# Moving weight low parts off GpSimd, adding value caches by DMA and turning the B queries sooner, in a hybrid attention layer

### What does this kernel compute?

```python
xn = rms_norm(x, norm_g)
h = xn @ w_in
qa, ka, va, ua, qi, ki, wi, qb, kb, vb, ub, ga, gb = split(h)
qa = rope(rms_norm(qa, q_norm_g)); ka = rope(rms_norm(ka, k_norm_g))
qi = rope(qi); ki = rope(rms_norm(ki, idx_k_norm_g))
ka, va, ki, kb, vb = [concat(cache, new) ...]       # sample only
# A: top-k keys by sum_h relu(qi.ki) * wi, then softmax(qa.ka) over them, times va
# B: stick-breaking: a = sigmoid(z) * prod_{later keys} sigmoid(-z), z = qb.kb, times vb
ya = (oa * silu(ua)) @ w_a_out; yb = (ob * silu(ub)) @ w_b_out
y = x + (sigmoid(ga) * ya + sigmoid(gb) * yb) @ w_o
```

### What was edited?

GpSimd makes no low parts: VectorE makes all of them. The caches of va and vb are added by a GpSimd-issued DMA that accumulates into the tiles, instead of a load and a GpSimd addition; va's goes out after head 6 of the B attention. The loads of ck_b and ck_a stand later in the queue of transfers. The B queries are turned right behind the A queries. On VectorE the rotation of the A keys comes after the split of vb's second half, and the splits of va's two units come later (behind the first and third fill of vb's second half).

```diff
--- before.py
+++ after.py
@@ -71,9 +71,6 @@
 AHEAD = 2
 PARTS = 2
 
-LOW_BY_POOL_AT_KEYS = [(U[("vb", 1)], 0), (U[("vb", 1)], 1), (U[("va", 0)], 0)]
-LOW_BY_POOL_AT_MIX = [(U[("wo0", 0)], 0), (U[("wo1", 0)], 0), (U[("wo1", 1)], 1)]
-LOW_BY_POOL = LOW_BY_POOL_AT_KEYS + LOW_BY_POOL_AT_MIX
 
 
 FILLS = [(name, half, j) for name, half in UNITS for j in range(KT if name in KEY_GROUPS else 1)]
@@ -143,8 +140,8 @@
 STEPS += between(fill_steps(("kb", 1), ("ka", 0)),
                  [("nothing",), ("turn_index_keys",), ("turn_index_queries",)] +
                  [("dots", h) for h in range(0, H, 2)] + [("nothing",)])
-STEPS += fill_steps(*UNITS[U[("qa", 0)]:U[("vb", 1)]]) + [("turn_queries",)]
-STEPS += between(fill_steps(("vb", 1)), [("turn_b_queries",)] + [("turn_keys", p) for p in range(3)])
+STEPS += fill_steps(*UNITS[U[("qa", 0)]:U[("vb", 1)]]) + [("turn_queries",), ("turn_b_queries",)]
+STEPS += between(fill_steps(("vb", 1)), [("nothing",)] + [("turn_keys", p) for p in range(3)])
 STEPS += [("turn_keys", 3)]
 STEPS += [("b_slot", t) for t in range(PIPE)]
 STEPS += [("a_slot", 0), ("a_slot", 1), ("turn_b_out",)] + [("a_slot", t) for t in range(2, PIPE)]
@@ -227,8 +224,6 @@
         ck_i = by(CT, sb_at("ck_i", CI, F32, at_cache))
         at_gates = at_cache + 4 * CI
         ck_b = by(PAIRS, sb_at("ck_b", CT * W, F32, at_gates))
-        cv_a = by(CT, sb_at("cv_a", CT * W, F32, at_gates))
-        cv_b = by(CT, sb_at("cv_b", CT * W, F32, at_gates + 4 * CT * W))
         ck_a = by(CT, sb_at("ck_a", CT * W, F32, at_gates + 8 * CT * W))
         gates = sb_at("gates", 2 * D, F32, at_gates)
         y_sb = by(2, sb_at("y_sb", 2 * UC, F32, at_gates + 8 * D))
@@ -301,14 +296,14 @@
         rq = rs[0:QN, KT:KT + 1]
 
 
-        wk_in, const_in, mask_in, xq_in, cache_i_in, cache_b_in, cache_ak_in, cache_av_in = (
-            sem(n) for n in ("wk_in", "const_in", "mask_in", "xq_in", "cache_i_in", "cache_b_in", "cache_ak_in", "cache_av_in"))
+        wk_in, const_in, mask_in, xq_in, cache_i_in, cache_b_in, cache_ak_in = (
+            sem(n) for n in ("wk_in", "const_in", "mask_in", "xq_in", "cache_i_in", "cache_b_in", "cache_ak_in"))
         x_in = [sem(f"x_in{c}") for c in range(KC)]
         first_in = [sem(f"first_in{c}") for c in range(UR)]
         raw_in = [sem(f"raw_in{s}") for s in range(RAW_RING)]
 
-        first_hi, first_lo, w_hi, w_lo, w_lo_pool, wk_hi_done, wk_lo_done, x_hi, x_lo = (
-            sem(n) for n in ("first_hi", "first_lo", "w_hi", "w_lo", "w_lo_pool", "wk_hi_done", "wk_lo_done", "x_hi", "x_lo"))
+        first_hi, first_lo, w_hi, w_lo, wk_hi_done, wk_lo_done, x_hi, x_lo = (
+            sem(n) for n in ("first_hi", "first_lo", "w_hi", "w_lo", "wk_hi_done", "wk_lo_done", "x_hi", "x_lo"))
         fill_done, out_act, out_dve, u_sig = (sem(n) for n in ("fill_done", "out_act", "out_dve", "u_sig"))
         const_ready, gains_ready = sem("const_ready"), sem("gains_ready")
 
@@ -322,7 +317,7 @@
         qi_rows, iqt_done, iqt_hi, iqt_lo = (sem(n) for n in ("qi_rows", "iqt_done", "iqt_hi", "iqt_lo"))
         dot_done, relu_done, acc_done, bias_done = (sem(n) for n in ("dot_done", "relu_done", "acc_done", "bias_done"))
 
-        kb_rows, vb_rows, qbt_done, qbt_hi, qbt_lo = (sem(n) for n in ("kb_rows", "vb_rows", "qbt_done", "qbt_hi", "qbt_lo"))
+        kb_rows, vb_added, qbt_done, qbt_hi, qbt_lo = (sem(n) for n in ("kb_rows", "vb_added", "qbt_done", "qbt_hi", "qbt_lo"))
         kb_hi, kb_lo, kb_moved = (sem(n) for n in ("kb_hi", "kb_lo", "kb_moved"))
         z_done, rest_done, sig_done, scan_done, a_done, at_done, at_out, pv_done, last_key_zero = (
             sem(n) for n in ("z_done", "rest_done", "sig_done", "scan_done", "a_done", "at_done", "at_out", "pv_done",
@@ -332,8 +327,8 @@
         k_squared, k_summed, k_rooted, k_scaled, k_gained, k_turned, ka_rows = (
             sem(n) for n in ("k_squared", "k_summed", "k_rooted", "k_scaled", "k_gained", "k_turned", "ka_rows"))
         q_squared, q_summed, q_rooted, qa_rows = (sem(n) for n in ("q_squared", "q_summed", "q_rooted", "qa_rows"))
-        va_rows, kat_done, kat_hi, kat_lo, qat_done, qat_hi, qat_lo = (
-            sem(n) for n in ("va_rows", "kat_done", "kat_hi", "kat_lo", "qat_done", "qat_hi", "qat_lo"))
+        va_added, kat_done, kat_hi, kat_lo, qat_done, qat_hi, qat_lo = (
+            sem(n) for n in ("va_added", "kat_done", "kat_hi", "kat_lo", "qat_done", "qat_hi", "qat_lo"))
         lg_done, mx_done, exp_done, pt_done, pt_out, av_done = (
             sem(n) for n in ("lg_done", "mx_done", "exp_done", "pt_done", "pt_out", "av_done"))
         a_gated, oat_done, oa_hi, oa_lo = (sem(n) for n in ("a_gated", "oat_done", "oa_hi", "oa_lo"))
@@ -352,6 +347,11 @@
 
             by_dve = fill[0] in BY_DVE
             eng.wait_ge(out_dve if by_dve else out_act, outs_before(fill, by_dve))
+
+        def wait_values(eng, name):
+
+            wait_out(eng, (name, 1, KT - 1))
+            eng.wait_ge(vb_added if name == "vb" else va_added, 16)
 
         def tokens_out(ap):
             return ap.rearrange("(t p) n -> p t n", p=P)
@@ -382,25 +382,24 @@
             load_cache(ck_i, 0, cache_i_in)
             load_unit(3)
             sp.dma_start(mask[0:QR], masks).then_inc(mask_in, 16)
-            load_cache(ck_b, CI, cache_b_in)
-            load_cache(cv_b, CI + CT * W, cache_b_in)
-            load_cache(ck_a, CI + 2 * CT * W, cache_ak_in)
             load_unit(4)
             for u in range(RAW_RING, len(UNITS)):
                 load_unit(u)
+                if u == U[("kb", 1)] + RAW_RING - 1:
+                    load_cache(ck_b, CI, cache_b_in)
                 if u == U[("kb", 1)] + RAW_RING:
                     sp.wait_ge(ki_rows, 1)
                     sp.dma_start(tokens_out(new_idx_k), ki[:, :, 0:HD]).then_inc(st_ki, 16)
                     sp.wait_ge(kb_rows, 1)
                     sp.dma_start(new_b_k, kbT).then_inc(st_kb, 16)
-                    load_cache(cv_a, CI + 3 * CT * W, cache_av_in)
+                    load_cache(ck_a, CI + 2 * CT * W, cache_ak_in)
                 if u == U[("va", 0)] + RAW_RING:
-                    sp.wait_ge(vb_rows, 1)
+                    wait_values(sp, "vb")
                     sp.dma_start(tokens_out(new_b_v), vb).then_inc(st_vb, 16)
                     sp.wait_ge(ka_rows, 1)
                     sp.dma_start(tokens_out(new_a_k), ka).then_inc(st_ka, 16)
                 if u == U[("gb0", 1)] + RAW_RING:
-                    sp.wait_ge(va_rows, 1)
+                    wait_values(sp, "va")
                     sp.dma_start(tokens_out(new_a_v), va).then_inc(st_va, 16)
                     sp.wait_ge(a_done, H)
                     sp.dma_start(xq_tm[0:QR], x_tm).then_inc(xq_in, 16)
@@ -502,10 +501,7 @@
                     pe.wait_ge(a_gated, 1)
 
             def wait_low(u, part):
-                if (u, part) in LOW_BY_POOL:
-                    pe.wait_ge(w_lo_pool, LOW_BY_POOL.index((u, part)) + 1)
-                else:
-                    pe.wait_ge(w_lo, split_count(u, part) - sum(1 for other in LOW_BY_POOL if other < (u, part)))
+                pe.wait_ge(w_lo, split_count(u, part))
 
             def fill(f):
                 name, half, j = f
@@ -618,7 +614,7 @@
 
             def weigh_b(h):
                 if h == 0:
-                    pe.wait_ge(vb_rows, 1)
+                    wait_values(pe, "vb")
                 pe.wait_ge(at_out, h + 1)
                 weigh(7, vb, h, pv_done)
 
@@ -690,7 +686,7 @@
 
             def weigh_a(h):
                 if h == 0:
-                    pe.wait_ge(va_rows, 1)
+                    wait_values(pe, "va")
                     pe.wait_ge(at_out, H)
                 pe.wait_ge(pt_out, h + 1)
                 weigh(6, va, h, av_done)
@@ -785,7 +781,7 @@
                     act.activation(qb[0:QN], bank[0:QN], ACT.Copy, scale=rq8[0:QN]).then_inc(out_act, 1)
                 elif name[0] == "g":
                     if name == "gb0":
-                        act.wait_ge(va_rows, 1)
+                        wait_values(act, "va")
                     c = (D if name[1] == "a" else 0) + UC * int(name[2])
                     act.activation(gates[0:QN, c:c + UC], bank[0:QN], ACT.Copy, scale=rq).then_inc(out_act, 1)
                 elif name in ("wb0", "wb1"):
@@ -996,8 +992,6 @@
             def w_low(u, parts=range(PARTS)):
                 s = u % RAW_RING
                 for k in parts:
-                    if (u, k) in LOW_BY_POOL:
-                        continue
                     cols = slice(UR * UC // PARTS * k, UR * UC // PARTS * (k + 1))
                     dve.wait_ge(w_hi, split_count(u, k))
                     dve.tensor_tensor(wlo[:, s, cols], raw[:, s, cols], whi[:, u % HI_RING, cols].bitcast(F32),
@@ -1170,6 +1164,8 @@
                 if u is not None:
                     w_low(u, range(PARTS // 2, PARTS))
 
+            LATE_SPLITS = {("ub", 1, 0): ("vb", 1, 0), ("vb", 1, 0): ("vb", 1, 2)}
+
```

(41 more changed lines are left out.)

### What does the profiler show before the change?

The page is one execution under the profiler, slowest core; times in us unless marked ns, Lnnn a source line. Parts: engine busy times, 40 slices in busy tenths (PEclk is TensorE's granted clock), DMA queues, the critical chain, the costliest instruction groups (busy, mean ns, idle before and its releaser), DMA issues.

```text
span 239.9 us, 2977 instructions; the slowest of 8 cores (226.8 to 239.9 us)
## 1 busy us (share of the span) xinstructions
PE 224.7 (94%) x1071; PEld 168.4 (70%) x1071; DVE 184.5 (77%) x256; ACT 145.7 (61%) x218; POOL 83.9 (35%) x57
## 2 busy tenths in 40 slices
PE   7699999999999999999958989999999999699894
PEld 6477767887767877876836868888766676466462
DVE  1499947859379968899996598676889983769972
ACT  4478375343356895728941852554299994999530
POOL 3680412021014589957860062311500000042841
PEclk9988888888888888888875888888999999999999
DMA  7999999208429409608700400392487799988701
GB/s 163 277 331 332 281 379 337 111 3 257 204 59 305 164 10 314 201 0 287 240 1 0 175 0 4 59 351 116 157 262 280 219 278 331 300 328 276 254 1 55
DMA packets 10142, 46.19 MB, mean 193 GB/s; under 512 B 1488, under 2 KB 1744, under 8 KB 5776
## 3 DMA queue, kind: packets, MB, share of 16 engines
q1 hardware_dynamic: 10128, 46.01, 59.4%
HBM read 41.35 MB, written 4.65 MB: 192 GB/s over the span
## 4 chain that ended last, share of the span: by engine, by line
PE 56%; DVE 21%; DMA 9%; ACT 7%; issue 3%; POOL 1%; SPq 1%; DVEq 0%; ACTq 0%; POOLq 0%
PE PS L537 40%; DVE wlo L1003 10%; DMA raw<-in_w_units 5%; DMA x_raw<-in_x_fm 3%; PE PS L447 3%; PE PS L434 3%; PE PS L606 3%; PE PS L582 2%; PE PS L572 2%; ACT whi L735 2%; PE PS L600 1%; DVE rot L1040 1%; POOL sig L1418 1%; DVE rot L1041 1%; ACT kb_odd L884 1%
## 5 line engine op out<-in xcount | busy, mean ns | idle before, releaser
L1003 DVE TENSOR_TENSOR wlo<-raw,whi 128x1024 fp32r<-128x1024 f32 x60 | 77.4, 1330 | 14.2 <-ACT whi L735 13.9
L735 ACT ACTIVATE whi<-raw 128x1024 fp32r<-128x1024 f32 x66 | 65.8, 1049 | 17.3 <-PE PS L537 9.6
L537 PE MATMUL PS<-whi,xhi 128*128 128x512 f32 (+1 forms) x168 | 72.8, 433 | 0.0
L537 PE MATMUL PS<-wlo,xhi 128*128 128x512 f32 (+1 forms) x168 | 71.8, 428 | 0.0
L537 PE MATMUL PS<-whi,xlo 128*128 128x512 f32 (+1 forms) x168 | 71.8, 427 | 0.0
L537 PEld LDWEIGHTS PS<-whi,xlo 128*128 128x128 f32 (+1 forms) x168 | 32.3, 192 | 11.1
L537 PEld LDWEIGHTS PS<-whi,xhi 128*128 128x128 f32 (+1 forms) x168 | 32.5, 193 | 10.9
L537 PEld LDWEIGHTS PS<-wlo,xhi 128*128 128x128 f32 (+1 forms) x168 | 32.5, 193 | 10.3
L1418 POOL TENSOR_TENSOR sig<-sig,rest 74x511 f32<-74x511 f32 x8 | 10.7, 1333 | 34.8 <-DVE rest L1267 34.8
L1358 POOL TENSOR_TENSOR wlo<-raw,whi 128x1024 fp32r<-128x1024 f32 x6 | 16.9, 2838 | 13.8 <-ACT whi L735 13.8
L905 ACT ACTIVATE aT<-PS 128x296 f32<-128x296 f32 x16 | 6.6, 412 | 19.0 <-PE PS L600 19.0
(11 more groups left out here) (207 smaller groups left out, 396.9 us busy)
## 6 DMA issues: line engine op xcount, KB each, us to landing
raw<-in_w_units SPq DMA_DIRECT2D x33, 1024.0 KB, 7.7
x_raw<-in_x_fm SPq DMA_DIRECT2D x8, 293.5 KB, 8.1
raw<-in_w_units SPq DMA_DIRECT2D x4, 256.0 KB, 7.7
out<-kbT SPq DMA_DIRECT2D x1, 1024.0 KB, 7.7
out<-vb SPq DMA_DIRECT2D x1, 1024.0 KB, 10.9
out<-ka SPq DMA_DIRECT2D x1, 1024.0 KB, 12.9
out<-va SPq DMA_DIRECT2D x1, 1024.0 KB, 11.7
ck_b<-in_caches SPq DMA_DIRECT2D x1, 512.0 KB, 17.1
```

Of the source, the lines that this page charges most:

```text
L537: mm = pe.matmul(out, lhsT, rhs, start=((half == 0 or single) and c + a + b == 0), stop=((half == 1 or single) and c == UR - 1 and a == 1) ...
L735: act.activation(whi[:, u % HI_RING, cols], raw[:, u % RAW_RING, cols], ACT.Copy).then_inc(w_hi, 1)
L1003: dve.tensor_tensor(wlo[:, s, cols], raw[:, s, cols], whi[:, u % HI_RING, cols].bitcast(F32), ALU.subtract).then_inc(w_lo, 1)
```

### How long did it take before?

| | before |
|---|---|
| median of 3 runs | 240.71 us (238.99 to 240.81) |
| the profiled execution | 241.87 us |
| its slowest core (3): span | 239.9 us |
| TensorE busy | 224.7 us (94%) |
| VectorE busy | 184.5 us (77%) |
| ScalarE busy | 145.7 us (61%) |
| GpSimd busy | 83.9 us (35%) |
| mean granted clock, cores 0 to 3 / 4 to 7 (median) | 0.869 / 0.980 |
| ck_b's load (512 KB), issue to landing | 17.1 us |
| span, cores 0 to 3 / 4 to 7 (median) | 238.5 / 229.8 us |

### What did the forecast say?

TensorE was taken to bound the kernel, busy 94% of the span. The stop, 3.64 us, and the clock, 2.6 us, sum to 6.2 us, 5.5 kept, with 0 to +0.5 us at the end: 235.2 us, range 230.5 to 240.0.

### What happened to the run time?

New time over old: 0.9709, so faster.

The changed kernel took 233.11 us (median of 6 runs, 232.21 to 234.87), against 240.59 us before (median of 6, 238.99 to 241.78): ratio 0.9709, 95% interval 0.9668 to 0.975, so faster by 7.5 us. The profiled execution took 232.98 us; its slowest core is core 4, with a span of 231.1 us. One thing has to be known to read these numbers: each core runs at a granted clock of its own, which differs from execution to execution, and the slowest core is one of those with a low clock.

The account below looks back on a forecast made before the run.

Parts of the forecast that it names:

- The stop and the clock: TensorE before the first key transpose after the B queries: 3.64 us standstill and 2.6 us clock dip both go, 6.2 us.
- The clock term: TensorE's two stretches after the stop: granted clock 0.66 and 0.75 against 0.81 before, so 2.6 us to regain.
- VectorE slowed beside GpSimd, and rid of it afterwards: VectorE at va's low parts (6.51 against 2.35 us) and the key rotation's first half, which loses about 4 us.
- The times of the low parts: VectorE, low parts of the B queries: estimated near 120.5 us, with va's two pairs behind them.
- the order and the slowness: B queries directly after the A queries, and VectorE freed of slow operations beside GpSimd; together they remove the 3.64 us stop.
- The end of the kernel: Three more low parts on VectorE, about 3.5 us, without GpSimd beside it; counted as 0 to +0.5 us.
- Late transfers, the way to end slower: Adding transfers land late, TensorE stops at first weighing of vb or va: 243.5 us; slower by over 1% given 0.07.
- the 17.1 us of a load of that size: Landing time of ck_b's 512 KB load, set beside vb's transfer, which can start some 20 us before its first weighing.
- How much is kept: On the throttled cores, 5.5 us kept of the 6.2 us sum, since later work may give some back.
- a give-back of 0.7 us: Later work after the stop may give back part of the 6.2 us, so 5.5 us were kept.

### Why was the prediction right, and what its size rested on?

The main cause of the gain: TensorE no longer stands still before the key transposes. It had waited there for the low parts of the B queries, 3.64 us on the slowest core, and behind the wait it worked 5.0 us at a granted clock of 0.50, where 0.81 had been. In the changed kernel, on cores of low clock, that wait is 0 and the clock there stays at 0.81 or above. With both kernels on a core of the same mean granted clock (0.866), TensorE began the B attention 5.89 us sooner, 3.89 us of it for the stop and 2.00 for the clock, and the last addition came 3.97 us sooner. The launches, 240.59 us before and 233.11 after, differ by 7.5 us; what is above 4 to 6 us goes with higher granted clocks in that session, as told below.

- **The stop and the clock, 6.2 us.** Right in mechanism, and nearly in size. Summed were 3.64 us of standing still and 2.6 us of clock; measured were 3.89 and 2.00 us, 5.89 together, and the stretch from 120 to 130 us went from 6.36 to 10.00 us busy at a granted clock of 0.81. The clock term was 0.6 us too large, since it was taken from means of whole stretches of 10 us: the clock had fallen already while TensorE still stood (0.66 over the 3.64 us of the stop), and there a low clock costs nothing. On all eight cores of the kernel before the granted clock fell to 0.50 (1.2 GHz, the lower of TensorE's two levels) in or behind this stop, on the four that had been at 0.81 as on the four at 1.00. The Trainium skill, "TensorE: Matmul & The Clock Gate", Part 1, says that a peak-current limiter takes a whole die to 13/16 of its clock once three of its cores run dense matmuls, and holds it there while the load lasts; the traces agree with the level (0.81 = 13/16). In the rest the measurement differs: in one execution cores 2 and 3 had a mean of 0.872 and 0.866, and cores 0 and 1 of the same die 0.992 and 1.000; and on core 3 the clock rose from 0.81 to 1.00 near 171 us, with TensorE 10.00 of 10.00 us busy on either side (160 to 170 and 170 to 180 us).
- **VectorE slowed beside GpSimd, and rid of it afterwards.** Right. va's pair fell from 6.51 to 2.36 us, the first operation of the key rotation from 2.43 to 0.42 us. The Trainium skill, "GPSIMD Engine Reference", section 1 (Specifications), says that GpSimd shares its SBUF interfaces with VectorE, with contention for VectorE instructions that have two SBUF inputs; the slowed ones here are such, and the traces agree.
- **The times of the low parts.** The low parts of the B queries were forecast near 120.5 us; they began at 117.53 us on the core of the same clock and ended 1.9 us later, at 119.43 us, 1 us ahead of the estimate.
- **Which part did it.** The prediction used both, the order and the slowness. On the cores that set the end (granted clock 0.862 to 0.874, medians of their spans) each took most of the gain by itself: with the turn alone moved those cores took 231.8 us against 239.1 (only five cores, 231.6 to 236.7, mean 233.4 against 238.8), with the low parts of vb and va alone on VectorE 235.8, and with the whole change but the turn's new place 234.1, against 233.1 for the whole. They do not add up, since both remove the same stop: on core 3, at 0.871, the low parts of vb and va alone brought the first product of the B attention from 133.53 to 128.48 us, the whole change to 127.64. The later places of va's splits and of the key rotation were not tried by themselves.
- **The end of the kernel, 0 to +0.5 us.** Right, as far as the spread lets one see. With only w_o's low parts moved to VectorE the kernel took 242.82 us beside 242.21 us, and cores of low clock 239.4 us (six cores, 236.3 to 241.6) beside 239.1 us. Two additions fell from 2.10 and 1.80 to 0.69 us, and three more low parts took their place.
- **Late transfers, the way to end slower.** It did not come. vb's adding transfer, 19 us ahead of the first product with vb (117.55 and 136.7 us), landed in 6.4 us; the 17.1 us of a load of that size was a cautious stand-in. With the additions back on GpSimd the kernel took 238.57 us, beside 238.07 us for the changed one on another chip: no gain from the transfers can be told from the spread.
- **How much is kept, 5.5 us.** Right for the low-clock cores taken together, whose span at a mean granted clock of 0.862 to 0.874 fell from 239.1 to 233.1 us by the median and from 238.9 to 233.8 us by the mean, but more than the pair that was followed step by step kept: of 5.89 us 3.97 were left at its end. The prediction had named a give-back of 0.7 us and no cause for it, so that its size fits is partly luck; the rows show two causes. 0.64 us was lost where the granted clock rose from 0.81 to 1.00: it did so near 171 us of the span in both, when the kernel before had more work left. And 1.6 us was lost behind a stop of 2.1 us in the A attention, where the granted clock was 0.80 and 0.86 in two stretches of 5 us; before the change the same stop of 2.2 us was followed by 1.00. This second fall is not peculiar to the change: core 7 of the kernel before had it behind the same stop (2.38 us, then 0.80, 0.50 and 0.85 in stretches of 2 us), and it is missing behind a stop of 2.24 us there on a low-clock core of the changed kernel with the turn put back (1.00 in each). What decides it stays open.
- **The measured 7.5 us is more than this.** Cores of other clocks were compared. Between core 3 before (239.9 us, clock 0.866) and core 4 after (231.1 us, clock 0.879), TensorE had gained 3.42 us at the turn of the A queries (112.39 - 108.97), ahead of the place of the change, in code that is the same but for cache loads, at windows from 0 to 40 us with 0.87 before and 0.94 after and from 40 to 80 us with 0.81 and 0.86. From there to the first product of the B attention it was (133.53 - 112.39) - (124.25 - 108.97) = 5.86 us, as on the cores of the same clock. Beside the kernel before on another chip the same changed kernel took 238.07 us against 242.41, 4.3 us less. So 4 to 6 us are the work of the code on a core of low clock, and the rest of the 7.5 us comes with the higher clocks of the first session. Why the changed kernel's low-clock cores had 0.874 to 0.925 in all six executions there, and about 0.87 in the later session, stays open; the range 230.5 to 240.0 held both results. In both sessions the changed kernel's median was the lower one.
- **Cores near full clock were left out.** Those at 0.984 or above gained more, 228.1 to 220.7 us in the same session, but did not set the time. There TensorE arrives at the stop sooner and waits longer, 5.2 us on core 6, with 1.7 us more for the A queries. In the changed kernel a stop of 2.0 us at a key transpose is left on them, now for the low parts of the keys (ka_odd), which the prediction, read on one core of low clock, did not have. The rows of core 6, before first, then changed:

```profile
100.03 2.79 DVE L1139 TENSOR_TENSOR qa<-qa,const 74x512 f32<-74x512 f32 x1
102.85 2.36 DVE L1040 TENSOR_TENSOR rot<-qa,const 74x128 f32<-74x128 f32 x1
```

```profile
100.18 0.69 DVE L1133 TENSOR_TENSOR qa<-qa,const 74x512 f32<-74x512 f32 x1
100.91 0.29 DVE L1034 TENSOR_TENSOR rot<-qa,const 74x128 f32<-74x128 f32 x1
```

GpSimd's two low parts of vb had slowed these two operations from 0.69 and 0.29 to 2.79 and 2.36 us, so here the slowness itself counts: with the turn alone moved, such cores took 224.2 us, 3.5 us longer than with the whole change.

### What carries over to other kernels?

Look for the place where the limiting engine stands still in a stretch that is otherwise full, and follow the wait back through the order of the engine that ends it: here moving one small job ahead of two large ones removed the stop, and so did, on the limiting cores, making the large ones faster. Two remedies of the same stop do not add. Where cores run at different granted clocks, compare cores of the same clock, step by step of the program, before a gain is put down to the code, and look at where the gain is given back. Take the steps from the engine that limits: another engine can be late by its own slack, as VectorE was by 1.72 us where TensorE was level. And when the clock falls behind a stop, count only the time in which the engine works at the low clock, not the stop itself a second time.

### What was not expected of the hardware?

- The granted clock went by pairs of cores: in one execution cores 2 and 3 had 0.872 and 0.866, 4 and 5 0.866 and 0.870, and cores 0, 1, 6 and 7 had 0.992 to 1.000. In one execution of the kernel before all eight stood at 0.963 or above, and it took 234.61 us, where its median in that session was 242.21.
- The slowness beside GpSimd is not a share of the whole operation: short operations took about 2 us more (0.29 to 2.36, 0.42 to 2.43, 0.69 to 2.79 us). The rows fit an operation that waits until the GpSimd operation beside it is over: on core 3 GpSimd made two low parts from 107.49 to 112.40 us, so by estimate 2.4 to 2.5 us each, with ends near 109.9 and at 112.4; the two slowed operations of VectorE ended at 110.16 and 112.55 us, and the next took 0.28 us. No run tried this by itself.
- What a stop costs in clock differs between cores of one execution. From the second key transpose to the first product of the B attention (4.63 us on core 3 of the changed kernel, with no stop) core 3 of the kernel before took 6.63 us (126.90 to 133.53), cores 0, 1 and 2 took 5.99, 5.80 and 5.87 us, behind stops of 3.6 us as well.
- A transfer that adds 512 KB into SBUF, issued by GpSimd, held that engine for 1.06 us, where its own addition of the same size took 3.12 us, and landed in 6.4 us.
